# Block 2's input projection by token group, in plain fp32

**Profiler page.** The page is one execution under the profiler, slowest core; times in us unless marked ns, Lnnn a source line. Parts: engine busy times, 40 slices in busy tenths (PEclk is TensorE's granted clock), DMA queues, the critical chain, the costliest instruction groups (busy, mean ns, idle before and its releaser), DMA issues.

```text
span 1234.6 us, 12855 instructions
## 1 busy us (share of the span) xinstructions
PE 1037.1 (84%) x4168; PEld 624.6 (51%) x4168; DVE 712.0 (58%) x1582; ACT 556.5 (45%) x1335; POOL 504.0 (41%) x555
## 2 busy tenths in 40 slices
PE   5989977899989958996577778778759987999996
PEld 4767646445433313552122223223229844998995
DVE  6332324887776655585466666665567554745743
ACT  5343341777544434353354443446343622634532
POOL 1000101777777776776467777776720000000000
PEclk9998798899999999999899999998989978999998
DMA  9412301999999999999999999999931341355420
GB/s 357 176 69 68 137 17 35 398 409 409 408 409 409 409 402 409 409 409 399 404 409 409 409 409 409 409 410 409 409 114 40 123 179 68 137 205 203 162 111 35
DMA packets 106430, 345.77 MB, mean 280 GB/s; under 512 B 10128, under 2 KB 10144, under 8 KB 106240
## 3 DMA queue, kind: packets, MB, share of 16 engines
q0 software_dynamic: 73856, 268.73, 54.8%
q1 hardware_dynamic: 32512, 76.27, 16.9%
HBM read 343.92 MB, written 1.05 MB: 279 GB/s over the span
## 4 chain that ended last, share of the span: by engine, by line
PE 47%; DMA 24%; POOL 12%; DVE 6%; issue 5%; ACT 5%; SPq 0%; DVEq 0%; ACTq 0%
DMA wblk<-in_expert_u,small 22%; PE banks L1695 12%; PE banks L1924 9%; PE banks L1680 8%; PE banks L2065 8%; POOL wblk L538 6%; POOL wblk L532 6%; PE banks L1951 3%; PE banks L2022 2%; PE banks L1847 2%; DMA wblk<-in_expert_v,small 2%; DVE wblk L1335 2%; PE banks L1830 1%; PE banks L1644 1%; ACT L782 1%
## 5 line engine op out<-in xcount | busy, mean ns | idle before, releaser
L1924 PE MATMUL banks<-wblk,area 128*128 128x512 f32 x1024 | 514.4, 634 | 130.6 <-ACT area L787 120.6
L1335 DVE SCALAR_TENSOR_TENSOR wblk<-wblk,banks 128x1024 f32<-128x1024 f32 x256 | 312.2, 1219 | 235.1 <-DMA wblk<-in_expert_u,small 234.7
L1924 PEld LDWEIGHTS banks<-wblk,area 128*128 128x128 f32 x1024 | 184.0, 195 | 414.6 <-ACT area L787 251.4
L532 POOL DMA_INDIRECT wblk<-in_expert_u,small x256 | 243.5, 951 | 121.7 <-issue 64.4
L538 POOL DMA_INDIRECT wblk<-in_expert_v,small x256 | 243.2, 950 | 122.2 <-issue 62.7
L782 ACT ACTIVATE small<-small 128x1 f32<-128x1 f32 x256 | 51.5, 201 | 328.1 <-DVE wblk L1335 327.6
L787 ACT ACTIVATE area<-ident,small 128x128 f32<-128x128 f32 x256 | 102.8, 401 | 10.7 <-PE banks L1924 2.4
L2065 PE MATMUL banks<-area_r 128*128 128x256 f32 x512 | 93.7, 286 | 2.2 <-DVE area_r L1585 2.2
L1695 PE MATMUL banks<-wblk_r,area_r 128*128 128x512 f32 x384 | 87.8, 389 | 0.0
L2065 PEld LDWEIGHTS banks<-area_r 128*128 128x128 f32 x512 | 81.2, 195 | 2.8 <-DVE area_r L1585 2.6
L1695 PEld LDWEIGHTS banks<-wblk_r,area_r 128*128 128x128 f32 x384 | 71.8, 188 | 14.7
(11 more groups left out here) (298 smaller groups left out, 1290.6 us busy)
## 6 DMA issues: line engine op xcount, KB each, us to landing
wblk<-in_w_ff SPq DMA_DIRECT2D x16, 2048.0 KB, 8.4
wblk<-in_w_in SPq DMA_DIRECT2D x8, 2048.0 KB, 12.2
wblk<-in_w_out SPq DMA_DIRECT2D x4, 2048.0 KB, 7.9
wblk<-in_w_peer_q SPq DMA_DIRECT2D x4, 2048.0 KB, 16.3
wblk<-in_expert_u,small POOLq DMA_INDIRECT x256, 14.8
wblk<-in_expert_v,small POOLq DMA_INDIRECT x256, 14.7
area<-in_w_in SPq DMA_DIRECT2D x1, 3072.0 KB, 51.3
row<-in_rows SPq DMA_DIRECT2D x1, 2564.0 KB, 21.4
```

The lines of the kernel that those rows point to most:

```text
L532: nc.gpsimd.indirect_dma_start(out=uring[r % RING], out_offset=None, in_=expert_u, in_offset=bass.IndirectOffsetOnAxis(ap=uidx[:, u % 3, k ...
L1335: nc.vector.scalar_tensor_tensor(out=uring[r % RING], in0=uring[r % RING], scalar=1.0, in1=dot_banks(u // HEADS)[:, :], op0=ALU.mult, op1= ...
L1924: ins = nc.tensor.matmul(pairs[t][:, 512 * half:512 * half + 512], diag_of[t][:, r % DIAGS, :], vring[r % RING][:, 512 * half:512 * half + ...
```

**Timings so far.**

| what | us |
|---|---|
| time, median of 3 runs | 1239.53 |
| the profiled execution, its own time | 1236.48 |
| its span | 1234.6 |
| TensorE busy (PE) | 1037.1 |
| VectorE busy (DVE) | 712.0 |
| ScalarE busy (ACT) | 556.5 |
| GpSimd busy (POOL) | 504.0 |
| expert rows' products, L1924 | 514.4 |

**Task.**

```python
# block 1, last part: y is the sum over 8 heads x 16 experts of gathered rows
act = gelu(einsum('nkd,nd->nk', expert_u[e], xt)); y = einsum('nk,nkd->nd', g * act, expert_v[e])
x = rmsnorm(h + y, norm_f_g)[:, N_META:]

# block 2
h = concatenate([meta_2, x], axis=1)                    # 16 + 256 tokens
u = rmsnorm_2(h, g_pre_mix)
q, k, v, xr, yr = split(u @ w_in, ...)                  # 512, 128, 128, 512, 512 columns
attn = sliding_window_attention_with_sinks(q, k, v, sinks)   # window 128, 8 heads on 2 kv heads
hr = rg_lru(causal_depthwise_conv(xr, conv_w, conv_b), ...)  # gates, then a linear scan over time
h = h + rmsnorm_2(concatenate([attn, gelu(yr) * hr], -1) @ w_out, g_post_mix)
f = square(relu(rmsnorm_2(h, g_pre_ffn) @ w_ff1)) @ w_ff2
out = (h + rmsnorm_2(f, g_post_ffn))[:, N_META:]
```

**Change tried.** The projection is split by token group. The jobs of tile 0 and the meta tokens (15 of them) are woven between tile 1's rows, two of eight k steps behind a row, four rows out of five from row 176 on, and ScalarE evacuates them between its row weights. The jobs of tile 1 (14 of them, 128 columns each) stay behind the last row. Both are plain fp32 products without high and low parts. yr of tile 0 is evacuated as it is and gets its GELU later; meta tokens are normed and tile 0 transposed from row 158 on. `w_out2` and the first feed-forward weights are loaded as soon as the gathers and rows have freed their buffers.

```diff
+NORM3_FROM, EARLY_FROM, EARLY_PACE = 158, 176, 5
+
+def proj2_plan(first):
+    t0, n = (META, P) if first else (META + P, P)
+    k0, kn = (0, META + P) if first else (META + P, P)
     jobs = []
     for c in range(4):
-        jobs.append((("xr", c), "T", 768 + c * P, 0, TOK))
+        jobs.append((("xr", c), "T", 768 + c * P, k0, kn))
     for c in range(4):
-        jobs.append((("q", c), "T", c * P, META, SEQ))
-    jobs.append((("k", 0), "T", 512, 0, TOK))
-    for t in range(3):
+        jobs.append((("q", c), "T", c * P, t0, n))
+    jobs.append((("k", 0), "T", 512, k0, kn))
+    for t in ((0, 2) if first else (1,)):
         jobs.append((("v", t), "N", 640, COL0[t], ROWS[t]))
     for c in range(4):
-        jobs.append((("yr", c), "T", 1280 + c * P, META, SEQ))
+        jobs.append((("yr", c), "T", 1280 + c * P, t0, n))
...
-    PJ, PJ2 = proj_plan(), proj2_plan()
+    PJ, PJ0, PJ2 = proj_plan(), proj2_plan(True), proj2_plan(False)
...
# SyncE: loads
-            sp_q.wait_ge(S("proj2_made"), 8)
+            sp_q.wait_ge(S("dot_ready"), ALL_ROWS)
             sp_q.dma_start(blk(1, [KD, W_COLS]), block_of(w_out2, W_COLS)).then_inc(S("w_out2_loaded"), 16)
-            sp_q.wait_ge(S("proj2_made"), len(PJ2))
             sp_q.dma_start(blk(0, [KD, W_COLS]), block_of(w_out2, 0)).then_inc(S("w_out2_loaded"), 16)
...
+            sp_q.wait_ge(S("row_used"), ALL_ROWS)
             load_ff1(0, 0)
+            sp_q.wait_ge(S("proj2_made"), len(PJ2))
             load_ff1(1, 1)
...
# ScalarE: among the rows, and behind them
+            def evac0(n):
+                (kind, i), _, _, t0, w = PJ0[n]
+                act.wait_ge(S("proj0_made"), n + 1)
...
+                    ins = nc.scalar.activation(geluy[:, i, 0:P], b[:, 0:P], ACT.Copy)
+                ins.then_inc(S("evac0"), 1)
...
-                    if (u, k) == (UNITS - 1, 0):
-                        act.wait_ge(S("uidx_ready"), UNITS)
-                        w2_highs(range(W2_EARLY))
+                    n, at_ = divmod(u * TOPK + k - EARLY_FROM - 8, EARLY_PACE)
+                    if 0 <= n < len(PJ0) and at_ == 0:
+                        evac0(n)
             sum_root(1)
-            uT_highs(range(4))
             final_root(1)
-            w2_highs(range(W2_EARLY, 4))
-            uT_highs(range(4, 6))
-            w2_highs(range(4, 10))
-            act.wait_ge(S("proj2_made"), 4)
-            w2_highs(range(10, 14))
...
             att_exps(1)
+            act.wait_ge(S("evac0"), len(PJ0))
+            nc.scalar.activation(geluy[:, :, 0:P], geluy[:, :, 0:P], ACT.Gelu_apprx_tanh).then_inc(S("gelu0_made"), 1)
             for c in range(4):
                 evac2("yr", c)
...
# VectorE: behind the rows
             add_experts(1)
             final_norm(1)
-            uT_lows(range(4))
             normed3(1, h[:, 1, :], P)
-            w2_lows(range(W2_EARLY, 4))
             turned3(range(4, 6))
-            uT_lows(range(4, 6))
-            w2_lows(range(4, 8))
...
-            w2_lows(range(8, 14))
             evac2("k", 0)
-            for t in range(3):
-                evac2("v", t)
+            evac2("v", 1)
...
# TensorE
+            def product2(job, b, ks, made):
+                _, kind, c0, t0, n = job
+                for k in ks:
+                    w, x_ = w2_slice(c0)[:, k, :], uT[:, k, t0:t0 + n]
+                    if kind == "T":
+                        ins = nc.tensor.matmul(b[:, 0:n], w, x_, start=(k == 0), stop=(k == KD - 1))
+                    else:
+                        ins = nc.tensor.matmul(b[0:n, 0:P], x_, w, start=(k == 0), stop=(k == KD - 1))
+                if KD - 1 in ks:
+                    ins.then_inc(S(made), 1)
...
                 second_mixing(r)
-                if r - (ALL_ROWS - TOPK) in (5, 7, 9, 11):
-                    turn3((r - (ALL_ROWS - TOPK) - 5) // 2)
+                if r - NORM3_FROM in (0, 2, 5, 7):
+                    turn3((0, 2, 5, 7).index(r - NORM3_FROM))
+                n, at_ = divmod(r - EARLY_FROM, EARLY_PACE)
+                if 0 <= n < len(PJ0) and at_ < 4:
+                    if (n, at_) == (0, 0):
+                        pe.wait_ge(S("uT_ready"), 4)
+                        pe.wait_ge(S("w_in2_loaded"), 48)
+                    if n >= 4 and at_ == 0:
+                        pe.wait_ge(S("evac0"), n - 3)
+                    product2(PJ0[n], ps(2 + n % 4), (2 * at_, 2 * at_ + 1), "proj0_made")
...
-                wh, wl = w2_high(m), w2_slice(c0, R32)
-                for k in range(KD):
-                    for i, (w, x_) in enumerate(((wh, uTh), (wh, uTl), (wl, uTh))):
...
-            for job in PJ2[:12]:
+                product2(job, ps(proj2_bank(nj)), range(KD), "proj2_made")
+
+            for job in PJ2[:10]:
                 project2(job)
...
-            for job in PJ2[12:]:
+            for job in PJ2[10:]:
                 project2(job)
```

More of the change, by code:

```diff
@@ L41 @@
 ROUTE_TICKS = 21
-W2_EARLY = 2
 ATT, KVH = 8, 2
@@ L110, in w_in_step @@
     return 0 if bi == 6 else W_IN_ORDER.index(bi)
-def proj2_plan():
+NORM3_FROM, EARLY_FROM, EARLY_PACE = 158, 176, 5
+def proj2_plan(first):
+    t0, n = (META, P) if first else (META + P, P)
+    k0, kn = (0, META + P) if first else (META + P, P)
     jobs = []
     for c in range(4):
-        jobs.append((("xr", c), "T", 768 + c * P, 0, TOK))
+        jobs.append((("xr", c), "T", 768 + c * P, k0, kn))
     for c in range(4):
-        jobs.append((("q", c), "T", c * P, META, SEQ))
-    jobs.append((("k", 0), "T", 512, 0, TOK))
-    for t in range(3):
+        jobs.append((("q", c), "T", c * P, t0, n))
+    jobs.append((("k", 0), "T", 512, k0, kn))
+    for t in ((0, 2) if first else (1,)):
         jobs.append((("v", t), "N", 640, COL0[t], ROWS[t]))
     for c in range(4):
-        jobs.append((("yr", c), "T", 1280 + c * P, META, SEQ))
+        jobs.append((("yr", c), "T", 1280 + c * P, t0, n))
     return jobs
@@ L294, in two_blocks_kernel @@
         xc = at(20, [4, TOK])
-        geluy = at(46, [4, SEQ])
+        geluy = at(24.25, [4, SEQ])
+        natM = at(24.25, [D])
         lr = at(8.5, [4, TOK])
@@ L300, in two_blocks_kernel @@
         uF = at(36, [KD, SEQ])
-        lm = at(24.25, [4, TOK])
+        lm = at(46, [4, TOK])
         wbd = row[:, 0:1024].rearrange("p (g c n) -> p g c n", g=2, c=4)
@@ L315, in w_slice, with proj2_bank, w2_slice @@
             return blk(i, [KD, W_COLS], dt)[:, :, c0:c0 + n]
-        def w2_slice(c0, dt=F32):
+        def proj2_bank(n):
+            return n % 8 if n < 10 else n - 6
+        def w2_slice(c0):
             if c0 < 1024:
[L320 to L341, removed]
+                return blk(2 + c0 // 512, [KD, W_COLS])[:, :, c0 % 512:c0 % 512 + P]
+            return wtail[:, :, c0 - 1024:c0 - 1024 + P]
         def z_bank(t, i):
@@ L823, in root @@
                                      bias=epsc[0:n, :]).then_inc(S("rms_ready"), 1)
[L825 to L837, removed]
+            def evac0(n):
+                (kind, i), _, _, t0, w = PJ0[n]
+                act.wait_ge(S("proj0_made"), n + 1)
+                if n == 0:
+                    act.wait_ge(S("lru_cleared"), 2)
+                b = ps(2 + n % 4)
+                if kind == "xr":
+                    ins = nc.scalar.activation(xr[:, i, CONV - 1:CONV - 1 + w], b[:, 0:w], ACT.Copy)
+                elif kind == "q":
+                    ins = nc.scalar.activation(q2T[:, i, 0:P], b[:, 0:P], ACT.Copy, scale=64 ** -0.5)
+                elif kind == "k":
+                    ins = nc.scalar.activation(k2T[:, 0:w], b[:, 0:w], ACT.Copy)
+                elif kind == "v":
+                    for kv in range(KVH):
+                        ins = nc.scalar.activation(v2[0:w, i, kv, 64 * kv:64 * kv + 64], b[0:w, 64 * kv:64 * kv + 64], ACT.Copy)
+                else:
+                    ins = nc.scalar.activation(geluy[:, i, 0:P], b[:, 0:P], ACT.Copy)
+                ins.then_inc(S("evac0"), 1)
             def sum_root(t):
@@ L866, in _ @@
                         decays()
-                    if (u, k) == (UNITS - 2, 8):
+                    if (u, k) == (HEADS + 1, 13):
                         act.wait_ge(S("h2_loaded"), 16)
-                        root(hM2[0:META, :], META, nat2[0:META, 2, :], 6, 9)
-                    if (u, k) == (UNITS - 1, 0):
-                        act.wait_ge(S("uidx_ready"), UNITS)
-                        w2_highs(range(W2_EARLY))
+                        root(hM2[0:META, :], META, natM[0:META, :], 6, 9)
+                    n, at_ = divmod(u * TOPK + k - EARLY_FROM - 8, EARLY_PACE)
+                    if 0 <= n < len(PJ0) and at_ == 0:
+                        evac0(n)
             sum_root(1)
-            uT_highs(range(4))
             final_root(1)
-            w2_highs(range(W2_EARLY, 4))
-            uT_highs(range(4, 6))
-            w2_highs(range(4, 10))
-            act.wait_ge(S("proj2_made"), 4)
-            w2_highs(range(10, 14))
             def evac2(kind, i):
```

(57 more changed lines are left out.)

**Predicted.** Gathers bound the expert rows; behind the last row TensorE's projection is on the chain. Savings of 15.4 us (projection), 2.3 us (splits) and 0.8 us (yr jobs) sum to 18.5 us, giving 1221 us, range 1213 to 1231.

**After the run.** Run time went down by 1.4%.

The kernel takes 1221.45 us, the median of 4 runs (1221.3 to 1223.62), against 1241.12 us for the kernel before, the median of 4 (1237.08 to 1242.85). The ratio is 0.9855, with a 95% interval of 0.9837 to 0.9872: faster by 1.3 to 1.6%.

A forecast was written before the change was run, and what follows sets the result against it.

The forecast's parts named there:

- The total: Whole kernel: savings behind the rows sum to 18.5 us, giving 1221 us; faster by over 0.5% with chance 0.90.
- largest term: Behind the last row: tile 1's projection alone takes about 20 us instead of 35.35 us, saving 15.4 us.
- The yr jobs: Projection's last four jobs: 11.55 us become 7.0 us, but only 0.8 us is collected, as ScalarE waited just 1.38 us.
- the stretch from the feed-forward to the end: Behind the projection: scans, products and feed-forward stay unchanged.
- Projection of tile 1 behind the rows: Behind the last row: ten plain fp32 jobs of 1.75 us plus 2.3 us, about 20 us, saving 15.4 us.
- The surcharge for the lower clock after the idle stretch: Start of tile 1's projection: TensorE leaves an idle stretch at the lower clock, adding 2.3 us to 17.5 us.
- Dropped splits: Before the projection: VectorE's weight splits, which held the last transposed block back by 2.36 us, go; 2.3 us saved.
- Room among the rows: Expert rows: fifteen woven jobs add some 0.4 us a row over 75 rows; about 0.4 us is idle, fitting narrowly.
- the way to a slower kernel that the prediction named: Expert rows: TensorE falls 0.3 us a row behind, 22 us return, 1243 us; slower by over 0.5% given chance 0.04.
- Plain fp32 in place of three passes: Tile 1's projection: 512 columns take 0.437 us, so 128 should take 0.109 us; a job 1.75 us.

**Why the prediction was right, and where it was not.**

**The main cause: fifteen of the twenty-nine projection jobs now run in time that TensorE had free.** With the same plain fp32 jobs put behind the rows again the kernel took 1249.77 us, 28.3 us more than with them among the rows (1221.45 us) and 11.3 us more than the kernel before on the same chip. Counted in the traces from the first dot, where VectorE begins on the gathered rows, to the end, it is 27.5 and 8.8 us more; there the fifteen jobs held the chain of waits for 30.09 us. Among the rows they cost nothing that can be seen: from the first dot to the last row's product the stage took 698.82 us before, 698.65 us after, and 698.46 us with the jobs left out. The gathers set the rows' pace, at 408 to 410 GB/s from 700 to 900 us in all three.

**The total.** 18.5 us were forecast, to 1221.0 us. The measured medians are 19.7 us apart, 1241.12 and 1221.45 us, and the two traces differ by 18.75 us from the first dot on. The sum was right because its largest term was. That the median came within 0.5 us of the forecast is partly luck: the time ahead of the first dot varies by more than that from trace to trace, and two misses nearly cancelled. The yr jobs gave 1.25 us more than forecast, and the stretch from the feed-forward to the end, forecast as unchanged, took 192.24 us instead of 190.80. There the granted clock over the first 52.6 us was 0.94 after and 0.97 before; the other three kernels, with the same feed-forward, took 190.90 to 191.86 us.

**Projection of tile 1 behind the rows, forecast 20 us and a saving of 15.4 us.** It took 19.71 us and saved 15.64 us. A job took 1.79 us at full speed (16 records, 0.112 us each; forecast 1.75 us). The surcharge for the lower clock after the idle stretch, forecast 2.3 us, came to 19.71 - 160 x 0.112 = 1.8 us: the granted clock was 0.50 (1.2 GHz) from 925 to 930 us, 0.89 on average over the next 5 us, and 1.00 from 935 us on.

**Dropped splits, forecast 2.3 us.** Measured 2.20 us, between the last row and the projection's first product, but not for the reason given. The prediction took the 2.36 us in which VectorE split weights as the time that held the last transposed block back. In the trace before, that piece ran beside TensorE's transposes, which ended at 923.44 us, and passed their end by only 0.33 us. The rest of the gain comes from the split of the transposed tokens, 0.64 us on ScalarE and then 1.31 us on VectorE, which stood on the chain behind it and was left out of the sum. The size of this term came right by luck.

**The yr jobs (the last four of the projection), forecast 0.8 us: this term was mis-sized.** The stretch from the gates' products to the first attention transposes fell from 17.88 to 15.83 us, by 2.05 us. The direction was right, ScalarE became the last to release the transposes (TensorE idles 2.21 us for it). Overlooked was, first, that the attention scores stood behind the last yr job in TensorE's queue, so the chain before ran past ScalarE's end at 979.01 us to 979.65 us; and second, that evacuating four half-width jobs took 0.68 us at a stretch, against three full-width ones in 0.94 us and the last of 0.38 us after its wait. So the 1.38 us that ScalarE had waited for the last yr job and the 0.64 us of scores were both gained, and the 0.64 us saved on evacuations paid for the added GELU of 0.63 us. The four yr jobs on TensorE took 7.41 us (forecast 7.0), off the chain.

**Room among the rows: this step failed.** The prediction took TensorE's 7.84 idle us of 50 (850 to 900 us, before) as what was left, 0.4 us a row, and called the fit narrow. With every woven product run twice, the row stage still took 698.95 us. Two things made the reading too small. The window also held 12 of the transposes that the change moves ahead; from 750 to 800 us, without any, TensorE idled 10.95 of 50 us, 0.56 us a row. And the idle share in the records understates the room: a row's four records are listed with 1.98 us when TensorE had to wait for the row, but in a full queue the next product starts 1.72 us after the first of them. So about 0.8 us of the 2.56 us were free, twice the forecast. For both reasons the way to a slower kernel that the prediction named, TensorE falling behind by 0.3 us a row, was farther off than it said.

**Plain fp32 in place of three passes** was forecast only as part of the sum. It costs TensorE more: with all jobs behind the rows they took 55.63 us in plain fp32 and split by token group, against 46.90 us in three passes and unsplit. The Trainium skill's page FP8 and Floating Point Precision, section "TensorE Precision Notes", says that true FP32 takes four passes through the array. The trace agrees: four times 512 columns at 2.4 GHz are 0.853 us at a column a cycle, and the output product took 2 x 0.437 = 0.874 us for 512 columns. The column a cycle is read from the three-pass products before, whose records of 272 columns started every 0.226 us at the granted clock of 0.50 (1.2 GHz). What plain fp32 gives back is 2.20 us of splits ahead of the projection. That it also frees the buffers of the high and low parts, and so makes room for the results of tile 0 during the rows, is read from the code and was not tried; nor was a kernel with three-pass jobs among the rows.

**What stays open.** The first dot came at 214.53 us in the trace before, and at 218.28 us with the change, 221.67 us with the jobs behind the rows, 217.53 us without them and 221.19 us with them doubled, over work that none of these kernels changes. Where the dot came at 218 us or later, the chain begins with the first weights, which land at 13.3 us. The medians of the kernels with the woven jobs left out and doubled (1218.09 and 1225.13 us) differ mostly by this, as far as their traces tell. One trace of the kernel before does not say whether its early start is its own or chance. The profiled execution before, at 1236.48 us, was 4.6 us under the median of its runs, which a start some 4 us later would nearly make up; with no second trace this is not shown. The numbers counted from the first dot do not rest on it: 18.75 us gained, 27.5 us lost with the jobs behind the rows, and the lengths of the row stage.

**What to carry to other kernels.**

Where one stage is bound by transfers and the next by TensorE, cut the next by what it depends on, and weave the part whose inputs are ready into the first; check afterwards that the transfers' rate and the stage's length stayed, as 408 to 409 GB/s and 698.65 us (698.82 before) did here. Don't read TensorE's room from the busy share, but from the distance between the starts of records that follow without a wait. And count a product format by the stage that it runs in: the form with more TensorE time (55.63 against 46.90 us) won here since half of its work moved to where that time was free.

**What the runs showed of the hardware.**

Four plain fp32 records of 512 columns were listed with 1.98 us when TensorE had to wait for them, and took 1.72 us from start to next start in a full queue. TensorE may be listed as busy 48.98 of 50 us while the engine still keeps up with gathers at 409 GB/s. The expert stage repeated to within 0.5 us in five traces (698.46 to 698.95 us), while the time up to its first dot varied by 7.1 us; a difference of a few microseconds between two traces has to be cut at such events before it is read.
